# Where the sums of squares, the last feed-forward products and the embedding products stand on TensorE at five stage entries

## The diff under test

Four things are put elsewhere, and no arithmetic is added or left out. In the last group of a feed-forward stage, each pair of result tiles gets all three kinds of products before the next pair begins; before, all eight tiles got two kinds first and then the third. In ple1 and ple20 the squares of pair 0 for the next stage are added between the two last gate tiles, and pairs 1 and 2 directly behind the gate; the last pair comes behind the first embedding pair, and two more embedding pairs stand ahead of the spread. In mix1 the squares come after one embedding pair instead of two, and VectorE makes a second part of a weight block before the factors instead of behind them. At the entry of a gated stage VectorE first updates all of h and then makes all second parts of x. The diff:

```diff
--- before.py
+++ after.py
@@ -870,15 +870,24 @@
                 pe.wait_ge(*squared.at(n, PAIRS - 1))
                 add_pair(sq, PAIRS - 1, b).then_inc(*sums_p.inc(n))
 
-            def add_weighted_squares(n, b):
-
-                for k in range(KD):
-                    if k % 2 == 0:
-                        pe.wait_ge(*squared.at(n, k // 2))
+            def add_weighted_pair(q, b):
+
+                for k in (2 * q, 2 * q + 1):
                     for t in range(TT):
                         mm = nc.tensor.matmul(ps[:, b, 2 * t:2 * t + 2], sq[:, k, t * P:(t + 1) * P], gain_pairs[:, k],
                                               start=(k + t == 0), stop=(k == KD - 1), skip_group_check=True)
-                mm.then_inc(*sums_p.inc(n))
+                return mm
+
+            def add_squares_behind(stage, q):
+
+                n = key_after(stage)
+                pe.wait_ge(*squared.at(n, q))
+                if n == "hyb":
+                    mm = add_weighted_pair(q, 4)
+                else:
+                    mm = add_pair(sq, q, 4)
+                if q == PAIRS - 1:
+                    mm.then_inc(*sums_p.inc(n))
 
             def spread(n, b, factors=1):
 
@@ -1017,14 +1026,16 @@
                             mm = add(tile, 2, lo, hid_hi)
                     elif g == GROUPS - 1:
                         wait_split(pe, (w_lo_d,), f, "out", g, i)
-                        for tile in range(KD):
-                            add(tile, 0, hi, hid_hi)
-                            add(tile, 1, lo, hid_hi)
-                        wait_hidden(pe, hid_lo_ready, f, g, i)
-                        for tile in range(KD):
-                            mm = add(tile, 2, hi, hid_lo)
-                            if tile in (1, 3, 5):
-                                mm.then_inc(*acc_ready.inc(f, tile // 2))
+                        for q in range(PAIRS):
+                            for tile in (2 * q, 2 * q + 1):
+                                add(tile, 0, hi, hid_hi)
+                                add(tile, 1, lo, hid_hi)
+                            if q == 0:
+                                wait_hidden(pe, hid_lo_ready, f, g, i)
+                            for tile in (2 * q, 2 * q + 1):
+                                mm = add(tile, 2, hi, hid_lo)
+                            if q < PAIRS - 1:
+                                mm.then_inc(*acc_ready.inc(f, q))
                     else:
                         wait_hidden(pe, hid_lo_ready, f, g, i)
                         wait_split(pe, (w_lo_d,), f, "out", g, i)
@@ -1146,10 +1157,10 @@
 
             def mix1():
                 pe.wait_ge(consts_in.sem, 16 * N_CONSTS)
-                embed("ple1", 0, 4, (0, 1))
+                embed("ple1", 0, 4, (0,))
                 add_first_pairs("mix1", 0)
                 add_last_pair("mix1", 0)
-                embed("ple1", 0, 4, (2,))
+                embed("ple1", 0, 4, (1, 2))
                 spread("mix1", 1)
                 embed("ple1", 0, 4, (3,))
                 mix_features(0, 0)
@@ -1297,6 +1308,10 @@
                         if n == 3:
                             mm.then_inc(*gate_p.inc(stage))
                             pe.wait_ge(*ple_d.at(stage, 1))
+                            if stage == "ple1":
+                                pe.wait_ge(*cols_ready.at("block"))
+                            if stage != "ple21":
+                                add_squares_behind(stage, 0)
                         if n == 2:
                             spread(stage, 1)
                         mm = split_features(dst[1], hi, lo, 1)
@@ -1315,12 +1330,13 @@
                 mm.then_inc(*spread_p.inc(stage, "e"))
 
             def hyb():
-                pe.wait_ge(*rb_ready.at("ple1"))
-                pe.wait_ge(*cols_ready.at("block"))
-                add_weighted_squares("hyb", 4)
-                embed("ple20", 1, 0, (0, 1))
+                add_squares_behind("ple1", 1)
+                add_squares_behind("ple1", 2)
+                embed("ple20", 1, 0, (0,))
+                add_squares_behind("ple1", 3)
+                embed("ple20", 1, 0, (1, 2))
                 spread("hyb", 6, 2)
-                embed("ple20", 1, 0, (2, 3))
+                embed("ple20", 1, 0, (3,))
                 embedding_kept(pe, "ple20", 0)
                 hyb_features(0, 0)
                 embedding_kept(pe, "ple20", 1)
@@ -1633,14 +1649,13 @@
                     through(mm, ("mla_o", n))
 
             def mla():
-                pe.wait_ge(*rb_ready.at("ple20"))
-                for q in range(PAIRS - 1):
-                    pe.wait_ge(*squared.at("mla", q))
-                    add_pair(sq, q, 4)
-                add_last_pair("mla", 4)
-                embed("ple21", 2, 0, (0, 1))
+                add_squares_behind("ple20", 1)
+                add_squares_behind("ple20", 2)
+                embed("ple21", 2, 0, (0,))
+                add_squares_behind("ple20", 3)
+                embed("ple21", 2, 0, (1, 2))
                 spread("mla", 5)
-                embed("ple21", 2, 0, (2, 3))
+                embed("ple21", 2, 0, (3,))
                 embedding_kept(pe, "ple21", 0)
                 hi, lo = wait_mla(0)
                 through(first_features("mla", [ps[:, 0, j * SEQ:(j + 1) * SEQ] for j in range(2)], hi, lo, True, mixer_x), ("down", 0))
@@ -2499,13 +2514,10 @@
 
                 for q in range(PAIRS):
                     update(q, h[:, 2 * q:2 * q + 2]).then_inc(*h_ready.inc(n, q))
-                    if n.startswith("ple"):
-                        if q == 1:
-                            second_parts(n, 0, gain)
-                    elif gain and q:
+                    if gain and q and not n.startswith("ple"):
                         second_parts(n, q - 1, gain)
                 if n.startswith("ple"):
-                    for q in range(1, PAIRS):
+                    for q in range(PAIRS):
                         second_parts(n, q, gain)
                     rest_of_gate(n, 1)
                     fold_pairs(n)
@@ -3198,8 +3210,8 @@
             ffn("ffn1", False)
             rest_of_mix(0)
             arrive("mix1", added("ffn1", 0.5, ("ffn1", 3 * GROUPS - 1)))
+            rest_of_mix(1)
             factors("mix1", b=0)
-            rest_of_mix(1)
             split_x("mix1", lambda k: col("norm_mix", k), 1)
             v.tensor_tensor(lbd[:], cols[:, column["lb0"]:column["lb0"] + RH], cols[:, column["lb1"]:column["lb1"] + RH],
                             ALU.subtract).then_inc(*lb_d.inc("logit"))
```

## The computation

```python
h = h + 0.5 * swiglu(rms_norm(h, norm_ffn2), w_ffn2_in, w_ffn2_out)
gate = jax.nn.sigmoid(rms_norm(h, norm_ple) @ w_ple_gate)
h = h + gate * (p @ w_ple_proj)                  # end of the first block
x = rms_norm(h, norm_final)
...
for i in range(2):                               # the second block
    hn = rmsnorm(h, attn_norm[i])
    mix = sb_rwkv_mixer(hn, ...) if i % 2 == 0 else mla_mixer(hn, ...)
    h = h + mix
    h = h + conv_glu(rmsnorm(h, ffn_norm[i]), ...)
    e = rmsnorm(p[i] @ ple_w_proj[i], ple_norm[i])
    gate = jax.nn.sigmoid(rmsnorm(h, ple_gate_norm[i]) @ ple_w_gate[i])
    h = h + gate * e
```

## Where the time went without the edit

| | |
|---|---|
| median of 3 runs | 1340.68 us (1334.25 to 1343.18) |
| the profiled execution: its time, its span | 1340.42 us, 1338.7 us |
| PE busy in the span | 1314.8 us (98%), 11744 products |
| DVE, ACT, POOL busy | 930.8 us (70%), 650.9 us (49%), 101.7 us (8%) |
| chain that ended last, by engine | PE 93%, DVE 4%, issue 1%, ACT 1% |

### Profiler output for the unedited kernel

One profiled execution on the slowest core, in us unless ns is written; L12 is line 12 of the kernel. 1 busy time (PEld: TensorE's weight loads), 2 busy tenths in 40 slices (PEclk: granted clock), 3 DMA queues, 4 the chain that ended last, 5 costly groups with the idle time before them and its releaser, 6 DMA issues.

```text
span 1338.7 us, 27426 instructions
## 1 busy us (share of the span) xinstructions
PE 1314.8 (98%) x11744; PEld 1271.8 (95%) x11744; DVE 930.8 (70%) x1232; ACT 650.9 (49%) x759; POOL 101.7 (8%) x103
## 2 busy tenths in 40 slices
PE   9999999999999999999999999999999899999998
PEld 8999999998899999999989889999999779999998
DVE  6766666786577666678774457777786786877677
ACT  6444444463446544555624534444365475444445
POOL 0000000152000000003020200000000160000000
PEclk9999999999999999989999999999998999999999
DMA  9555565533255555533430045555543404555540
GB/s 363 193 201 204 200 210 187 178 135 118 108 208 190 190 199 206 189 127 130 163 108 4 1 162 190 206 197 188 195 163 135 164 1 158 192 200 204 189 157 32
DMA packets 34911, 219.14 MB, mean 164 GB/s; under 512 B 4411, under 2 KB 6884, under 8 KB 9612
## 3 DMA queue, kind: packets, MB, share of 16 engines
q1 hardware_dynamic: 32032, 215.62, 45.6%
q10 hardware_dynamic: 2796, 2.31, 0.6%
HBM read 216.72 MB, written 1.06 MB: 163 GB/s over the span
## 4 chain that ended last, share of the span: by engine, by line
PE 93%; DVE 4%; issue 1%; ACT 1%; DMA 0%; POOL 0%; POOLq 0%; ACTq 0%; DVEq 0%
PE ps L957 47%; PE ps L1003 17%; PE ps L1136 2%; PE ps L920 2%; PE ps L1118 2%; PE ps L900 2%; PE ps L1628 2%; PE ps L1083 2%; PE ps L1277 2%; PE ps L926 1%; PE ps L1207 1%; PE ps L1670 1%; PE ps L1701 1%; PE ps L1459 1%; DVE arena L2977 1%
## 5 line engine op out<-in xcount | busy, mean ns | idle before, releaser
L2598 DVE TENSOR_TENSOR weights_second_parts<-weight_bays,weights_first_parts 128x2048 fp32r<-128x2048 f32 x130 | 296.4, 2288 | 123.6 <-ACT weights_first_parts L1828 123.4
L1828 ACT ACTIVATE weights_first_parts<-weight_bays 128x2048 fp32r<-128x2048 f32 x130 | 248.3, 1914 | 216.7 <-PE ps L957 177.1
L957 PE MATMUL ps<-x_first_part,weights_first_parts 128*128 128x256 f32 x1472 | 195.6, 276 | 0.0
L957 PE MATMUL ps<-x_first_part,weights_second_parts 128*128 128x256 f32 x1472 | 194.5, 275 | 0.0
L957 PE MATMUL ps<-x_second_part,weights_first_parts 128*128 128x256 f32 x1472 | 194.5, 275 | 0.0
L957 PEld LDWEIGHTS ps<-x_first_part,weights_first_parts 128*128 128x128 f32 x1472 | 179.1, 192 | 0.6 <-issue 0.6
L957 PEld LDWEIGHTS ps<-x_first_part,weights_second_parts 128*128 128x128 f32 x1472 | 179.2, 192 | 0.2 <-DVE weights_second_parts L2598 0.2
L957 PEld LDWEIGHTS ps<-x_second_part,weights_first_parts 128*128 128x128 f32 x1472 | 179.2, 192 | 0.0
L1003 PE MATMUL ps<-hidden_first_part,weights_first_parts 128*128 128x256 f32 x704 | 136.2, 275 | 0.0
L1003 PE MATMUL ps<-hidden_second_part,weights_first_parts 128*128 128x256 f32 x704 | 131.6, 275 | 0.0
L1003 PE MATMUL ps<-hidden_first_part,weights_second_parts 128*128 128x256 f32 x704 | 131.5, 275 | 0.0
(11 more groups left out here) (476 smaller groups left out, 2348.6 us busy)
## 6 DMA issues: line engine op xcount, KB each, us to landing
weight_bays<-in_conv_in SPq DMA_DIRECT2D x44, 1024.0 KB, 4.8
weight_bays<-in_ffn_in SPq DMA_DIRECT2D x42, 1024.0 KB, 4.8
weight_bays<-in_ffn_out SPq DMA_DIRECT2D x22, 1024.0 KB, 4.7
weight_bays<-in_conv_out SPq DMA_DIRECT2D x22, 1024.0 KB, 4.8
weight_bays<-in_mix_in SPq DMA_DIRECT2D x19, 1024.0 KB, 4.9
weight_bays<-in_hyb_in SPq DMA_DIRECT2D x13, 1024.0 KB, 4.9
weight_bays<-in_ple_gate SPq DMA_DIRECT2D x12, 1024.0 KB, 4.8
weight_bays<-in_mix_out SPq DMA_DIRECT2D x4, 1024.0 KB, 4.8
```

Source lines behind the costliest of these rows:

```text
L957: mm = nc.tensor.matmul(dst, w[:, k, j * P:j * P + width], x[:, k], start=(n + k == 0), stop=(n == 2 and k == KD - 1))
L1828: nc.scalar.activation(hi, raw, ACT.Copy).then_inc(*w_hi_ready.inc(f, g, kind, of - g))
L2598: v.tensor_tensor(lo, raw, hi, ALU.subtract).then_inc(*w_lo_d.inc(f, g, kind, of - g))
```

## Forecast, written ahead of the run

The prediction took TensorE to bound the kernel everywhere the change acts, with gains only from its idle stretches and clock. Terms of 3.8 (hyb and mla), 2.8 and 1.1 sum to 7.7 us, taking 1340.7 to 1333 us, range 1327 to 1339.

## On the chip

New time over old: 0.9962, so close to no change.

| | before | changed |
|---|---|---|
| median | 1340.62 us (1334.25 to 1343.18, 19 runs) | 1334.26 us (1332.27 to 1338.08, 19 runs) |
| ratio of the runs | | 0.9962 (0.9951 to 0.9972) |
| profiled execution: time, span, mean granted clock | 1340.42, 1338.7, 0.993 | 1332.35, 1330.6, 0.998 |

The medians differ by 6.4 us, the ratio says 0.4% (5.1 us of 1340.6), and the two profiled executions are 8.1 us apart. The three answers differ mostly because executions of one kernel differ in the clock that TensorE was granted (last row, for the two profiled ones), and the time follows the clock. The profiled execution of the changed kernel is one of its fastest; in 7 of its 19 executions the mean clock was 0.994 or 0.995, and these took 1336.02 to 1338.08 us.

The account below looks back on a forecast made before the run.

Parts of the forecast that it names:

- The clock stays up in hyb and mla: Entries of hyb and mla: squares broken into runs of 8, 16 and 8 keep TensorE's clock from falling to 0.50.
- hyb 2.3 us: Entry of hyb: the first mixer products start about 2.3 us earlier because the clock stays up.
- mla 1.5 us: Entry of mla: mixer products about 2.3 us earlier, VectorE's norm part only about 1 us; counted as 1.5 us.
- Gated entries 2.8 us: Entries of ple1, ple20, ple21: waits of 0.54 and 0.41 us for first parts of x go, 2.8 us together.
- mix1 1.1 us gained: Entry of mix1: the 1.30 us wait nearly goes, x's split no longer behind a weight block's second part; 1.1 us.
- The strongest way to the other side: Sixteen squares still lower the clock, and norms come about a microsecond later at each of five entries; about 1343 us.

## Looking back

### Why the prediction held in its sum, and where it did not in its terms

The forecast was 1333 us, 7.7 us less than before; the medians fell by 6.4 us to 1334.26, the ratio of the executions says 5.1 us, and the profiled executions differ by 8.1 us. The main cause of the outcome is TensorE's clock at the entries of hyb and mla. Splitting the one run of 32 narrow products into two runs with one embedding pair between, and changing nothing else in the kernel before, took it from 1339.30 to 1335.12 us (ratio 0.9963, 0.9951 to 0.9976), which is the ratio of the whole change (0.9962). Putting the one run back into the changed kernel gave 1336.70 us (ratio 0.9979, 0.9962 to 0.9996), with the clock at 0.50 again at both entries.

- **The clock stays up in hyb and mla: right in every trace.** The granted clock there was 1.00 in place of 0.50 (2.4 and 1.2 GHz). It fell at both entries in each of the three traces with the 32 products in one run, and at neither in the five traces with the run split. TensorE had been busy without a gap before it fell: in the kernel before it ran 32 products of one or two columns. The Trainium skill, in "TensorE: Matmul & The Clock Gate", section "Why this matters for your kernels", ties such a drop to idle gaps between bursts of products; here the trace shows it with PE busy for the whole stretch, so the measurement decides. In 7 of its 19 executions the changed kernel had a mean clock of 0.994 or 0.995 all the same, and no trace shows where it fell in them.
- **hyb 2.3 us: 2.3 measured, but not by the path that was forecast.** The forecast had the first mixer product 2.3 us earlier and nothing behind it. It came 3.3 us earlier (601.62 and 598.29 us), 0.4 of them from the stages before, so hyb's entry gained 2.9. Then VectorE (the split of x, two weight blocks and the embedding's squares, 596.6 to 609.6 us in the chain) became the path, TensorE waited 0.4 us for it at the embedding sums, and 0.6 us went back. That the two misses cancel is luck.
- **mla 1.5 us: the term was too small, 3.25 measured.** The step that failed was that VectorE would end a wait later in mla and keep its own pace, so that only a part of TensorE's 2.3 us would count. TensorE's first mixer product gained 3.1 us instead (1017.20 and 1010.27 us, less the 3.8 gained before), and VectorE took none of it back. The wait of 1.1 us for the second part of the latent (the narrow result of mla's first products) is in both traces, ending at 1035.48 and 1028.44 us: VectorE's work ahead of it starts behind TensorE's sums of the latent's squares, for which VectorE stood idle 4.30 us before the change and still 2.80 us after it, so it moved up with TensorE.
- **Gated entries 2.8 us: right in kind, 3.55 measured.** The forecast counted ple1's waits of 0.54 and 0.41 us three times over. The kernel before with only the feed-forward results finished pair by pair (and VectorE updating all of h ahead of the second parts of x) had the stretch from the last feed-forward product to the first second-part product of the gate in ple1 at 3.6 instead of 5.0 us and in the two others at 4.2 instead of 5.2. In ple20 and ple21 waits of 0.18 and 0.19 us for the first parts of x were left. The term was short because a wait in brackets is not all that TensorE loses: the products ahead of it start every 0.11 us, but each is recorded as 0.28 us long, and the wait is counted from that end, 0.17 us too late, and the first product behind each wait holds the next one back by up to 0.1 us more. So ple1 shrank by 1.5 us where the two named waits add up to 0.95.
- **mix1 1.1 us gained: wrong, 0.8 us lost.** The failed step was that the wait of 1.30 us hung on VectorE's second part of a weight block. It hung on ScalarE, which copies the last embedding pair out before it makes the first parts of x, and it was 1.30 us again after the change. With ScalarE doing these two the other way round, and nothing else changed, the time from the spread to the first mixer product was 1.7 us instead of 3.0. The Trainium skill calls ScalarE's queue strictly first in, first out ("TensorE: Matmul & The Clock Gate", section "Architectural detail: the array is 16× 32×32, not 1× 128×128"); by that, work that is ready waits behind work that is not, and the chain here shows just that. The 0.8 us lost are the new wait ahead of the squares, 0.52 us in brackets: with one embedding pair ahead of the squares instead of two TensorE came to them before VectorE had folded them, while as many products as before stand ahead of the last embedding pair. A further loss is that the clock now falls at this entry in some executions: in two of four traces with the squares behind one embedding pair, the next two pairs took 5.39 us instead of 3.70, and in none of the four traces with the old order did it fall there. With mix1's old order put back, the changed kernel took 1331.89 us, against 1333.85 for the changed kernel beside it.
- **The sum.** By the two profiles the parts are 2.33 + 3.25 + 3.55 - 0.78 = 8.35 us, less 0.28 at the start of the program: 8.07. The low terms for mla and the gates made up for mix1, which is luck. The medians gained 1.7 us less than the profiles, as the changed kernel's profile is one of its fastest executions, at a clock of 0.998, and 7 of the 19 stand at 0.994 or 0.995; the forecast gave these falls no term.
- **The strongest way to the other side: it did not come about where it was put.** The fear was that 16 squares in a row still bring the clock down. They did not in hyb or mla in any of four traces of the changed order, but in two of four they did in mix1. There a wait of 0.5 us stands ahead of them, but that the wait is what makes the difference is not shown: in two traces (the one run put back, and ScalarE's order turned round) the clock also fell in the output stage, during 16 one-column products that took 2.53 and 2.82 us instead of 1.84, with no wait ahead of them. The other half of the fear, norms about a microsecond later at all five entries, came about in mix1 alone (0.8 us); the other four entries became shorter.

### What to carry to other kernels

Look at the granted clock wherever TensorE does narrow products in a row, even when it is busy throughout; if the clock falls there, break the run with wide products that have to be done anyway, and count the price at the wide products that follow. Before a wait is put down to an engine, follow that engine's own order of work back: the first parts of x waited for an unrelated copy that stood ahead of them. Give differences of a few tenths of a per cent only from many executions, with the clock of each beside its time: with the feed-forward results finished pair by pair alone, the profiles differed by 6.4 us and the medians by 1.6.

### What the runs showed of the hardware

The clock is not a property of the kernel alone: the changed kernel's clock fell at mix1's entry in one trace and not in another, and the executions of the kernel before had mean clocks from 0.991 to 0.998 and times from 1333.82 to 1343.24 us. Two of its 38 executions with a listed clock had 0.998, the value of the changed kernel's trace, in which the clock fell only at the very end; so the run of 32 narrow products seems to bring the clock down in most executions and not in all, though neither of these two has a trace. The Trainium skill says on its page "TensorE: Matmul & The Clock Gate", section "What's actually happening", that the gate's windows run freely and don't start with the kernel; that the same products met a fall in one execution and none in another agrees with it.

A line through the 100 executions whose clock is listed, with one slope for all kernels and one constant for each, rises by 1.25 us for each 0.001 of clock lost and leaves 0.45 us of scatter, so nearly all the spread between executions is the clock. The kernel before had a mean clock of 0.9936 and 0.9939 in its two sets of 19, the changed kernel 0.9962 and 0.9974 in its 19 and 10: by the slope (an estimate) that is 3 to 4 us, the larger part of the gain. The constants say what is left at an equal clock (estimates too): the changed kernel is 1.4 us faster than the kernel before, the kernel before with only the run split is 0.5 us slower than it, and with only the feed-forward results finished pair by pair 2.9 us faster. So splitting the run gains through the clock and through nothing else.

In all eight traces the clock is also at 0.50 at the end of the program. In six of them it falls about when TensorE ends its last product or after that; in the other two it falls a little earlier, within the one-column products named above. The change leaves that stage alone.
